# Moving a norm and a first projection panel across a stage border, and one gate panel to a later stage

### What does this kernel compute?

```python
for l in range(2):
    if l == 0:                                   # first mixer, "a"
        mix, state = mlstm_layer(rmsnorm(h, norm_mix[0]), ...)
    else:                                        # second mixer, "b"
        kv = rmsnorm(h, norm_kv) @ w_kv          # shared keys and values
        q = rmsnorm(h, norm_mix[1]) @ w_q_b
        mix = stick_breaking_attention(q, concat(past, kv), ...) @ w_out_b
    h = h + mix
    h = h + jnp.square(jax.nn.relu(rmsnorm(h, norm_mlp[l]) @ w_up[l])) @ w_down[l]
y = rmsnorm(h, norm_final)
# inside mlstm_layer: q, k, v, o, gates = split(x @ w_in)
# h = rmsnorm(numerator / denominator, g_head);  h = sigmoid(o) * h;  return h @ w_out
```

### What was edited?

In `out_and_mlp` of the first MLP the last of the eight turns over the hidden width is taken out of the loop. As each k-tile of `h` is finished in it, ScalarE and VectorE split it and add its squares for the second mixer; TensorE then computes the second mixer's first query panel into banks 5 to 7, with the norm's sums (banks 2 to 4) between its k-tiles. `mixer_b` loses its norm and its first panel, and its first two further tiles no longer wait for a read-out. In `mixer_a` panel 5 of the third pair moves from the third to the last pair's stage, whose fills now stand between `u`, `k` and `v` as well; the sigmoids of the third pair's gates follow in that stage.

```diff
-    FILL_LAST = {"u": 0, "k": 0, "v": 0, "wsp": 1, "out": 0, "scores": 1, "dc": 1, "dcs": 1, "num": 3}
+    FILL_THIRD = {"u": 1, "k": 1, "v": 1, "wsp": 1, "out": 0, "scores": 1, "dc": 3, "dcs": 2, "num": 3}
+    FILL_LAST = {"u": 1, "k": 1, "v": 1, "wsp": 1, "out": 0, "scores": 1, "dc": 1, "dcs": 0, "num": 1}
+
+    PANELS_AT = [[(p, 4), (p, 5)] + [(p + 1, x) for x in range(4)] for p in range(HP - 2)]
+    PANELS_AT += [[(HP - 2, 4)] + [(HP - 1, x) for x in range(4)], [(HP - 2, 5), (HP - 1, 4), (HP - 1, 5)], []]
...
+        if p == HP - 1:
+            turned_out = [None, None] + turned_out
...
             def squares(p):
+                if p != HP - 2:
+                    output_gates(p)
...
+                    if x == ("v", HP - 1, (0, 1)):
+                        output_gates(HP - 2)
...
-            dense_first(pe, m, w, 0, 0, 0, s.x)
-            norm_pe(pe, m, s)
...
             for e in range(NT, TILES):
                 pe.wait_ge(w.split, e // NT + 1)
-
-                pe.wait_ge(w.tile_free[0], e - 1)
+                if e >= NT + 2:
+
+                    pe.wait_ge(w.tile_free[0], e - 1)
...
-            norm_act(act, m, s, m.h, None)
-            norm_act_rs(act, m, s)
...
-            norm_dve(dve, m, s, m.h, None)
...
-                read_out(tau, m.bank[tau if tau < NT else tau % 2])
+                read_out(tau, m.bank[5 + tau if tau < NT else tau % 2])
...
-            with pe.Fori(1, CH) as i:
+            with pe.Fori(1, CH - norm_after) as i:
                 turn(i, 0)
+            if norm_after:
+                turn(CH - 1, 0)
+
+                def sums():
+                    pe.wait_ge(w.tile_free[2], USES_OUT + CH * USES_C)
+                    norm_pe(pe, m, after.s, 2)
+                dense_first(pe, m, after.w, 0, 0, 0, after.s.x, between=sums, at=KT - 2, bank0=5)
...
+                for k in range(KT):
+
+                    for t in range(NT):
+                        act.wait_ge(w.tile_free[t], USES_OUT + (CH - 1) * USES_C + UT + k + 1)
+                    act.activation(m.xhi[:, k, :], m.h[:, k, :], ACT.Copy).then_inc(after.s.hi, 1)
+                    norm_square(act, m, after.s, m.h, k)
+                norm_act_rs(act, m, after.s, 2)
...
+                    if ending:
+                        dve.wait_ge(after.s.hi, k + 1)
+                        dve.tensor_tensor(m.xlo[:, k, :], m.h[:, k, :], f32(m.xhi[:, k, :]), ALU.subtract).then_inc(after.s.x, 1)
+                        norm_add(dve, m, after.s, k)
```

More of the change, by code:

```diff
@@ L182, in __init__ @@
     def __init__(self, own, panels):
-        self.w, self.panels = weight_sems(own.sem), panels
+        self.w, self.s, self.panels = weight_sems(own.sem), norm_sems(own.sem), panels
 def head_loads(sp, m, head, w=None, panels=0):
@@ L226, in dense_panel, with dense_first @@
         dense_tile(pe, m.whi[slot], m.wlo[slot], KT, 0, m.xhi, m.xlo, t, m.bank[t]).then_inc(w.tile_ready, 1)
-def dense_first(pe, m, w, n, slot, before, x, between=None):
+def dense_first(pe, m, w, n, slot, before, x, between=None, at=KT // 2, bank0=0):
     pe.wait_ge(w.split, n + 1)
@@ L236, in dense_first @@
     for k in range(KT):
-        if k == KT // 2 and between is not None:
+        if k == at and between is not None:
             between()
@@ L242, in dense_first @@
             xh, xl = m.xhi[:, k, t * TW:(t + 1) * TW], m.xlo[:, k, t * TW:(t + 1) * TW]
-            pe.matmul(m.bank[t][:, 0:TW], wh, xh, start=(k == 0), stop=False)
-            pe.matmul(m.bank[t][:, 0:TW], wh, xl, start=False, stop=False)
-            last = pe.matmul(m.bank[t][:, 0:TW], wl, xh, start=False, stop=(k == KT - 1))
+            pe.matmul(m.bank[bank0 + t][:, 0:TW], wh, xh, start=(k == 0), stop=False)
+            pe.matmul(m.bank[bank0 + t][:, 0:TW], wh, xl, start=False, stop=False)
+            last = pe.matmul(m.bank[bank0 + t][:, 0:TW], wl, xh, start=False, stop=(k == KT - 1))
             if k == KT - 1:
@@ L302, in norm_dve, with norm_pe, norm_act_rs @@
         norm_add(dve, m, s, k)
-def norm_pe(pe, m, s):
+def norm_pe(pe, m, s, bank0=3):
     pe.wait_ge(s.acc, KT)
     for t in range(NT):
-        pe.matmul(m.bank[3 + t][:, 0:TW], m.ones[:, :], m.acc[:, t * TW:(t + 1) * TW], start=True, stop=True)\
+        pe.matmul(m.bank[bank0 + t][:, 0:TW], m.ones[:, :], m.acc[:, t * TW:(t + 1) * TW], start=True, stop=True)\
             .then_inc(s.sum, 1)
-def norm_act_rs(act, m, s):
+def norm_act_rs(act, m, s, bank0=3):
     for t in range(NT):
         act.wait_ge(s.sum, t + 1)
-        act.activation(m.rs[:, t * TW:(t + 1) * TW], m.bank[3 + t][:, 0:TW], ACT.Ln, bias=m.eps[:, 0:1],
+        act.activation(m.rs[:, t * TW:(t + 1) * TW], m.bank[bank0 + t][:, 0:TW], ACT.Ln, bias=m.eps[:, 0:1],
                        scale=1.0 / D).then_inc(s.ln, 1)
@@ L526, in mixer_a @@
     FILL = {"u": 1, "k": 1, "v": 1, "wsp": 2, "out": 1, "scores": 2, "dc": 3, "dcs": 2, "num": 3}
-    FILL_LAST = {"u": 0, "k": 0, "v": 0, "wsp": 1, "out": 0, "scores": 1, "dc": 1, "dcs": 1, "num": 3}
+    FILL_THIRD = {"u": 1, "k": 1, "v": 1, "wsp": 1, "out": 0, "scores": 1, "dc": 3, "dcs": 2, "num": 3}
+    FILL_LAST = {"u": 1, "k": 1, "v": 1, "wsp": 1, "out": 0, "scores": 1, "dc": 1, "dcs": 0, "num": 1}
+    PANELS_AT = [[(p, 4), (p, 5)] + [(p + 1, x) for x in range(4)] for p in range(HP - 2)]
+    PANELS_AT += [[(HP - 2, 4)] + [(HP - 1, x) for x in range(4)], [(HP - 2, 5), (HP - 1, 4), (HP - 1, 5)], []]
+    PANELS = [(0, x) for x in range(4)] + [x for stage in PANELS_AT for x in stage]
+    PANEL_NO = {x: i for i, x in enumerate(PANELS)}
     def items_of(p):
@@ L537, in items_of @@
         turned_out = [("out", p - 1, (h2, g)) for h2 in range(2) for g in range(3)] if p else []
+        if p == HP - 1:
+            turned_out = [None, None] + turned_out
         for i, x in enumerate(late):
-            out += turned_out[i:i + 1] + [x]
+            out += [y for y in turned_out[i:i + 1] if y] + [x]
         return out + [("num", p, x) for x in range(3)] + [("dcs", p, x) for x in range(3)]
     def tiles_of(p):
-        if p == HP:
-            return []
-        return list(range(2 * NT)) + (list(range(2 * NT, 6 * NT)) if p < HP - 1 else [])
+        return list(range(len(PANELS_AT[p]) * NT))
     def plan(p):
         thirds = [(t, part) for t in tiles_of(p) for part in range(len(THIRDS))]
-        fill, out = FILL if p < HP - 1 else FILL_LAST, []
+        fill, out = FILL if p < HP - 2 else FILL_THIRD if p == HP - 2 else FILL_LAST, []
         items = items_of(p)
@@ L569, in tau_of @@
     def tau_of(p, t):
-        return TAU0 + 4 * NT + 6 * NT * p + t
+        return TAU0 + PANEL_NO[PANELS_AT[p][0]] * NT + t
     def taken(p, panel):
-        return TAU0 + 6 * NT * p + (panel + 1) * NT
+        return TAU0 + (PANEL_NO[p, panel] + 1) * NT
     with ExitStack() as c:
@@ L621, in mixer_a, with panel_in @@
         last128 = win[:, 3088 - P:3088].rearrange("(k p) j -> p k j", p=P)
[L623 to L631, removed]
+        def panel_in(p, x):
+            return (lambda i: win_v[(2 * p + 8, 2 * p + 9, p + 4, p, 2 * p + 16, 2 * p + 17)[x]]), NT
+        panels = [(lambda i: last128, NT), (lambda i: last128, 0)] + [panel_in(*x) for x in PANELS]
         stages = [(1, panels)]
@@ L949, in take, with output_gates @@
                 last.then_inc(num_out, 1)
-            def squares(p):
+            def output_gates(p):
                 act.wait_ge(w.tile_free[0], taken(p, 5))
@@ L954, in squares @@
                     act.activation(m.h[:, 2 * p + h2, :], m.h[:, 2 * p + h2, :], ACT.Sigmoid).then_inc(o_ready, 1)
+            def squares(p):
+                if p != HP - 2:
+                    output_gates(p)
                 act.wait_ge(num_out, 3 * p + 3)
@@ L1008, in read_out @@
             def read_out(tau):
-                e = (tau - TAU0) % (6 * NT)
-                p, panel, t = (tau - TAU0) // (6 * NT), e // NT, e % NT
+                (p, panel), t = PANELS[(tau - TAU0) // NT], (tau - TAU0) % NT
                 ts = slice(t * TW, (t + 1) * TW)
@@ L1015, in read_out @@
                 if panel >= 4:
-                    if p == 0 and e == 4 * NT:
+                    if p == 0 and panel == 4 and t == 0:
                         dve.wait_ge(spilled, 16 * KT)
@@ L1291, in mixer_b @@
         sbias, nsbias = sb("bias_sample", [P, PAIRS]), sb("minus_bias_sample", [P, PAIRS])
-        w, s = m.heads[2].w, norm_sems(own.sem)
+        w, s = m.heads[2].w, m.heads[2].s
         landed, spilled, filled, chain = own.sem("b_landed"), own.sem("h_spilled"), own.sem("fills"), own.sem("dve_step")
@@ L1826, in _, with out_and_mlp @@
                         sample_queries(pq)
-def out_and_mlp(nc, m, own, w_out, w_up, w_down, gain, gather, head, after):
+def out_and_mlp(nc, m, own, w_out, w_up, w_down, gain, gather, head, after, norm_after):
     with ExitStack() as c:
@@ L1948, in _, with turn @@
             m.outputs = []
-            with act.Fori(0, CH) as i:
+            def turn(i):
```

(25 more changed lines are left out.)

### Where does the old version spend its time?

How to read it: one execution, slowest core, us unless ns; L and a number is a source line. 1 busy time by engine, 2 the same in 40 slices (tenths; PEclk the granted TensorE clock), 3 DMA queues, 4 the chain that set the end, 5 groups by cost and what they waited for, 6 DMA issues and landing times. The chain is left out here.

```text
span 3114.5 us, 49363 instructions
## 1 busy us (share of the span) xinstructions
PE 2889.3 (93%) x19749; PEld 2629.0 (84%) x19749; DVE 1378.7 (44%) x1993; ACT 844.5 (27%) x1666; POOL 758.7 (24%) x452
## 2 busy tenths in 40 slices
PE   5999998999999999978998899888799999999996
PEld 4989867999999999966766677666699999999995
DVE  4322434444433344444546554654544443334442
ACT  3121122211110011124455545555421111001114
POOL 4212201323323323322112111110123323323320
PEclk8999988999999999989999999999899999999997
DMA  5666434233233233223333333333311111111111
GB/s 159 176 150 193 79 29 91 68 95 91 85 94 94 81 94 94 81 96 96 112 109 107 110 112 113 99 106 109 124 48 48 41 47 47 40 47 47 40 47 63
DMA packets 362482, 277.68 MB, mean 89 GB/s; under 512 B 31394, under 2 KB 353954, under 8 KB 360290
## 3 DMA queue, kind: packets, MB, share of 16 engines
q1 hardware_dynamic: 341002, 258.18, 28.6%
q10 hardware_dynamic: 21336, 17.47, 2.8%
HBM read 251.58 MB, written 91.11 MB: 110 GB/s over the span
## 5 line engine op out<-in xcount | busy, mean ns | idle before, releaser
L162 POOL CAST w_hi<-w_raw 128x1024 fp32r<-128x1024 f32 x194 | 209.9, 1082 | 1664.0 <-PE bank L214 901.7
L212 PE MATMUL bank<-p_u_hi,w_hi 128*128 128x352 f32 x1536 | 496.5, 323 | 14.5 <-DVE p_u_lo L1994 14.5
L212 PE MATMUL bank<-x_hi,w_hi 128*128 128x352 f32 x1536 | 496.9, 323 | 2.9 <-DVE p_q L1752 2.9
L213 PE MATMUL bank<-p_u_lo,w_hi 128*128 128x352 f32 x1536 | 495.6, 323 | 0.0
L214 PE MATMUL bank<-p_u_hi,w_lo 128*128 128x352 f32 x1536 | 495.4, 323 | 0.0
L214 PE MATMUL bank<-x_hi,w_lo 128*128 128x352 f32 x1536 | 494.5, 322 | 0.0
L213 PE MATMUL bank<-x_lo,w_hi 128*128 128x352 f32 x1536 | 493.9, 322 | 0.0
L164 POOL TENSOR_TENSOR w_lo<-w_raw,w_hi 128x1024 fp32r<-128x1024 f32 x194 | 484.4, 2497 | 15.6
L2002 DVE TENSOR_TENSOR h<-bank,h 128x352 f32<-128x352 f32 x384 | 200.0, 524 | 492.4 <-PE bank L214 492.4
L1954 ACT ACTIVATE p_relu<-bank 128x352 f32<-128x352 f32 x192 | 89.4, 465 | 1037.4 <-PE bank L214 1032.5
L212 PEld LDWEIGHTS bank<-p_u_hi,w_hi 128*128 128x128 f32 x1536 | 288.5, 188 | 18.7 <-issue 18.7
(11 more groups left out here) (250 smaller groups left out, 4602.6 us busy)
## 6 DMA issues: line engine op xcount, KB each, us to landing
k_pages<-in_cache_k SPq DMA_DIRECT2D x64, 512.0 KB
w_raw<-in_w_up SPq DMA_DIRECT2D x64, 512.0 KB, 4.0
v_pages<-in_cache_v SPq DMA_DIRECT2D x64, 512.0 KB, 4.7
w_raw<-in_w_down SPq DMA_DIRECT2D x64, 512.0 KB, 3.4
p_pages<-k_pages SPq DMA_DIRECT2D x256, 128.0 KB, 2.4
p_pages<-v_pages SPq DMA_DIRECT2D x256, 128.0 KB, 2.4
w_raw<-in_w_in_a SPq DMA_DIRECT2D x26, 512.0 KB, 4.6
h<-h_spill ACTq DMA_DIRECT2D x16, 528.0 KB, 7.4
```

The costliest lines, as they stand in the source:

```text
L162: pool.tensor_copy(m.whi[slot][:, :], m.wraw[slot][:, :]).then_inc(w.hi, 1)
L212: pe.matmul(bank[:, 0:TW], wh, xh, start=(k == 0), stop=False)
L213: pe.matmul(bank[:, 0:TW], wh, xl, start=False, stop=False)
```

### How long did it take before?

| what | value |
|---|---|
| median of 3 runs | 3125.04 us (3115.96 to 3125.34) |
| profiled execution, its own time | 3116.25 us |
| its span in the profile | 3114.5 us |
| mean granted TensorE clock | 0.971 |
| TensorE busy | 2889.3 us, 93%, 19749 matmuls |
| VectorE, ScalarE, GpSimd busy | 44%, 27%, 24% |

### Did it help?

About level: a run takes 0.29% less time than it did.

| | before | after |
|---|---|---|
| median | 3117.23 us (17 runs) | 3109.35 us (17 runs) |
| ratio after/before | | 0.9971, 95% interval 0.9962 to 0.9981 |
| profiled execution, its span | 3114.5 us | 3108.3 us |
| mean granted clock | 0.971 | 0.973 |

A forecast was written before the change was run, and what follows sets the result against it. Taken as bound by TensorE: the first mixer saves 11 to 12 us and gives 3.5 back, net 8 less; the border counts 1 us slower to 1 faster. Sum 8 us less, 0.26%, so 3117 us; range 3104 to 3127.

The forecast's parts named there:

- The opening (13 us to about 5) and its neighbours: First mixer, last pair's opening, 428 to 441 us: 13 us become about 5; with neighbouring waits and slow matmuls 11 to 12 saved.
- The last gate panel, ending late: First mixer, end of last pair: two sigmoids, a read-out and a third of a tile before the squares cost 3.5 us.
- Net: 8 us less in the first mixer: First mixer: the 11 to 12 us saved less the 3.5 us given back, 8 us less.
- The border's block starts 7.5 us later: Border to the second mixer: panel and norm sums keep TensorE ahead of the barrier, so the block starts some 7.5 us later.
- The border gains nothing: Border to the second mixer: copies of h land 7.5 us later, near 1399; counted 1 us slower to 1 us faster.
- The copies end 30.6 us after the block's start: Border, before: first read-out of q, waiting for all eight copies of h, comes 30.6 us after the block's first transfer issue.
- The MLP's last turn costs nothing: First MLP's last turn, which takes on norm and first query panel: the prediction's sum has no term for its cost.
- The way to slower: Copies start still later and the last pair's shorter fills behind numerators expose ScalarE's copies: 3129 us; slower had chance 0.08.
- the forecast of 1 us either way: Border to the second mixer: counted as 1 us slower to 1 us faster.

### Why was the prediction right, and where it missed?

The prediction said 8 us less, all of it from the first mixer and nothing from the border. Measured: ratio 0.9971 (0.9962 to 0.9981), 9 us less; with the first mixer's change alone 10 us less (0.9969), with the border's alone none (1.0008, 1.0000 to 1.0017). **The main cause is the gate panel of the third pair moved into the last pair's stage, with dense work now also between the small instructions of that stage's opening.** It filled a stretch in which TensorE had waited for ScalarE and run at a granted clock of 0.50; at 428 to 441 us the clock is now 1.00, and the small work between the first spread and the first pair rows takes 7.8 us where it took 17.3. Whether the panel had to move, or the two panels already in that stage could have been spread over its opening, no run shows.

- *The opening (13 us to about 5) and its neighbours save 11 to 12 us.* Right in kind, too small: 14 us. The opening gives the 9.5 us above. From there to the last state addition it is 47.7 us where it was 54.6, with 15 matmuls (2.4 us) fewer, so 4.5 us more are saved: 1.7 us are waits of the transposes out that are gone, and most of the rest the matmuls from 441.1 to 446.7 us that still ran at half clock in before.
- *The last gate panel, ending late, gives 3.5 us back.* Right in kind, too small: between the last state addition and the first transpose out it is 11.4 us where it was 6.9, 4.4 us more. The gate tile's last six matmuls, which now stand in that gap, took 2.1 us at half clock and would be 1.0 at full clock. With two thirds behind each numerator instead of one it was 6.9 again.
- *Net: 8 us less in the first mixer.* Too small: the 14 us, and 1.0 us of matmuls that moved behind the last state addition, less the 4.4 us are some 10.5, and the trace has 10.4 us from the third pair's second spread to the first transpose out. Four other profiles with the same first mixer have 10.0 to 10.4. Counted from the second pair's squares the first profile has only 8.9 us, near the forecast by luck: it holds 1.6 us of half clock at the third pair's opening, in work that the change leaves as it was. Three of the eight profiles have this loss, one of them without the first mixer's change; a second profile of the changed kernel has not.
- *The border's block starts 7.5 us later.* Right: its first issue came 15.0 us after the MLP's last matmul, where it had come after 7.3 us.
- *The border gains nothing, because the copies of h bind.* Right in kind: TensorE stood 22.1 us before its sixth tile, then ran at half clock for some 2 us of loss. With the wait for the copies moved to the first write of h the stand fell to 8.4 us, and with the copies also queued behind the first pages the kernel took 3097.77 us, 0.9932 of before.
- *The copies end 30.6 us after the block's start.* This step failed: that number was read from the first read-out of q in before, but that read-out followed the inverse root, whose last activation ended just ahead of it (1391.44 and 1391.54 us). The last copy there was issued at 1381.4 us and the slowest of the eight took 8.1 us to land, so all had landed by 1389.5 us. In the kernel after, the copies need 27.5 us (1361.21 to 1388.71). TensorE went on 45.0 us after the MLP's last matmul, where about 48 had been forecast. Here is ScalarE's last row ahead of the read-out in before, and what the view of the copies there says of their issue (ns min/median/max, first and last start) and landing:

```profile
1390.36 1.08 ACT L320 ACTIVATE rms_inverse<-rms_inverse 128x1056 f32<-128x1056 f32 x1
```

```profile
L1372 SPq DMA_DIRECT2D h_spill<-h x8: 433/1140/4350, 1370.7 to 1381.4; - x8
DMA to landing us min/median/max: 5.0/6.2/8.1
```

- *The MLP's last turn costs nothing.* It was left out of the sum, silently. It costs 2.6 us (845.0 against 842.5 us from the first matmul of the block to the last; 4 with the border's change alone), 1.4 us of it two waits of TensorE for banks that VectorE takes late, the rest not located. With the 2 us that the border gave back it nets to near zero, so the forecast of 1 us either way was right through two errors.
- *The way to slower: shorter fills behind the numerators expose ScalarE's copies.* They didn't: the trace has no wait of TensorE there beyond those of before.

The absolute number, 3117 us, was taken from the 3125 us of three runs; the median of 17 is 3117, so the forecast lies 7.65 us above the measured 3109.35 for that reason, not for the mechanism.

Two readings stand beside the Trainium skill. With waits of up to 2.4 us between its small instructions TensorE's granted clock stood at 0.50 from 428 to 441 us, though its rows were busy for 11.07 of the 13 us, and with dense work between the same instructions at 1.00. The Trainium skill, "TensorE: Matmul & The Clock Gate", section "What's actually happening", has two states of the clock, 1.2 GHz idle and 2.4 GHz busy, and none between; these two readings are its two levels. And with the wait for the copies moved but the queue's order kept, TensorE waited 5.4 us for pages issued behind the copies, and not at all with the pages issued first. The Trainium skill, "DMA: Bandwidth & Descriptors", section "Queues, rings and completion order", says that on each DMA engine descriptors are consumed in the order of the ring. These runs agree with it but don't single it out, for the pages were then also issued earlier, from 1372.5 us instead of 1382.7.

### What carries over to other kernels?

Move dense work to where small dependent work leaves the engine waiting at a low clock: here the stage that gave up a panel became 11.5 us shorter, and the one that took it on only 1.0 us longer. When work is taken ahead of a barrier, ask which transfers start behind that barrier and who waits for them: they move with it, and the gain ends there. A read-out that begins when two things are nearly ready at once says nothing on how long either takes; look for the second one's own rows before using the number.

### What did the runs show that had not been expected?

One transfer of 8 KB and two of 2 KB that bring the attention's biases in short rows are issued first in the second mixer's block. The two small ones land 8.2 and 12.6 us after their issue, and VectorE's first use of them waits for them until 1375.08 us, 13.9 us after the block's first issue. With the wait for the copies out of the way they are the next thing that binds: in both kernels that wait for the copies only before the first write of h, TensorE stood 8.4 us, and VectorE's first read-out began right behind that use of the biases (1375.35 us in one of them). The row of VectorE in the kernel after:

```profile
1375.08 0.17 DVE L1743 TENSOR_SCALAR p_minus_bias<-p_bias 128x16 f32<-128x16 f32 x1 [23.67 <-DMA p_bias_sample<-in_sb_bias]
```
